# Half-height low-part query weights in the attention scores, and two slots for the attention output

## The chip, the cores and the metric

The program runs on one core of one Trainium2 chip. The metric is the time of one execution on the device in microseconds (us). The kernel before took 3859.62 us, the median of 3 runs (3858.7 to 3862.11).

## The reference, cut to what matters

The program is one layer of a decoder for a prompt of 2048 tokens and for 8 samples of 8 new tokens each. A layer norms its input, projects it, runs two mixers side by side (sparse attention with 8 query heads and 2 key/value heads of width 64, and a state-space layer), mixes their outputs, and ends in an MLP of width 4096. The change touches one product of the prompt's attention: queries times keys.

```python
def sparse_attend(q, kg, vg, valid):
    qg = q.reshape(B, Q, N_KV_HEADS, Q_PER_KV, HEAD_DIM).astype(jnp.float32)
    logits = jnp.einsum('bqngd,bqknd->bqngk', qg, kg.astype(jnp.float32)) * (HEAD_DIM ** -0.5)
    logits = jnp.where(valid[:, :, None, None, :], logits, NEG)
    p = jax.nn.softmax(logits, axis=-1)
    o = jnp.einsum('bqngk,bqknd->bqngd', p, vg.astype(jnp.float32))
```

`valid` marks the 256 keys that an indexer chose for each query. The kernel computes dense scores over all earlier keys and adds a mask.

## The kernel before, in words

**Numbers in two parts.** Where float32 accuracy is wanted at the speed of the faster format (`F32R`), a number x is held as a high part (x rounded to that format) and a low part (the rest). Queries lie in DRAM as `qh_d` and `ql_d`, keys as `kh_d` and `kl_d`. In the keys' on-chip tile `KS[:, kv]`, which is 128 partitions high, one half of the partitions holds the high part of key head kv and the other half its low part: high in partitions 0 to 63 for head 0, in 64 to 127 for head 1 (`load_keys`, L1425). The queries' tiles `qh` and `ql` hold the same 64 rows twice, once in each half, so that one product over 128 partitions gives query times (high key + low key). A block of scores is thus two matmuls that add up in one PSUM bank: `qh` against `KS` (L1590), then `ql` against `KS` (L1591). Both have weights of 128 rows by 128 columns and stream up to 512 columns of keys.

**Stages.** The prompt has 16 tiles of 128 queries, worked in four groups of four, s = 0 to 3. Before the attention of a group stands its selection (the search for the 256 best keys, mostly VectorE and ScalarE work). Group s has 32(s+1) steps of attention (`attend_step`, L1623), one for each bank of up to 512 keys of each head of each tile: 320 steps in all. One step on TensorE is, in this order:

- `turn_prob`: up to 4 transposes of probabilities (L1603), once ScalarE has raised them (L1908);
- `scores`: the two matmuls for a bank s+2 steps ahead (L1590, L1591);
- `values`: up to 4 products of turned probabilities with V into `po` (L1612; plain float32, two records each), for the bank two steps back;
- after the last bank of a tile, `turn_output`: 4 transposes of the normalised output `o` (L1620).

The other engines follow: VectorE adds the mask to the scores and takes the running maximum (`mask_scores`, L2263, L2269), ScalarE takes the exponential over the whole head (L1908) and copies the transposes out of PSUM (L1902), VectorE normalises a finished tile from `po` into `o` (`output`, L2249).

**Order.** One list, `plan`, gives the order of all units of work, and every engine walks it. It puts the steps of a group's attention between units of the MLP of the group before: `U` (up projection, L1532) and `D` (down projection, L1564). The samples' attention lies beside group 0. The indexer's products (L1580) are in the selection stages; their weights are only 64 rows high.

**Loads.** `load_query` (L1357) loads the queries of one tile and one key head with four DMAs of 128 KB on SyncE's queue: `qh` and `ql`, each into both halves. For the first tile of a group both heads are loaded at unit `AB`, at the start of the attention stage, and the masks behind them; for the other tiles the loads run ahead. TensorE waits at L1586 for all loads of that head.

**Space.** `qh`, `ql`, the masks `mk`, `prob`, `pT`, `o` and the rest lie one behind the other in one region of each partition (L1089 to L1098).

Of the kernel before, what the change touches and what calls it, by code (L numbers as in the profile page):

```python
# [8 lines left out]
F32 = mybir.dt.float32  # L9
F32R = mybir.dt.float32r  # L10
# [4 lines left out]
P = 128  # L15
# [11 lines left out]
HD = 64  # L27
NH, NKV, NIH = 8, 2, 4
QPK = NH // NKV
# [391 lines left out]
class Count:  # L421
# [9 lines left out]
    def wait(self):  # L431
        self.eng.wait_ge(self.sem, self.n)
# [350 lines left out]
def blend(nc, A, ident, par):  # L783
# [136 lines left out]
    def stream(g):  # L920
        out = [("u", g, j) for j in range(4)]
        for m in range(ND - 2):
            out += [("d", g, 2 * m), ("d", g, 2 * m + 1), ("u", g, 2 * m + 4), ("u", g, 2 * m + 5)]
        return out + [("d", g, c) for c in range(NU - 4, NU)]
# [4 lines left out]
    for g in range(NG):  # L929
        for x in [("wo", g, h, k) for h in range(2) for k in range(8)] + stream(g):  # L930
            if x[0] == "wo":
                mine, slot_of[x], turn_of[x] = (x[3],), x[3], 2 * g + x[2] + 1
            else:
                n = stream(g).index(x)
# [72 lines left out]
    piece_no, index_bank, n, m = {}, {}, 0, 0  # L1007
# [11 lines left out]
    head_no, score_no, turn_no, prob_no, bank_of, n = {}, {}, {}, {}, {}, 0  # L1019
    for s, ts in enumerate(ATTEND):  # L1020
        j = 0
        for t in ts:
            for h in range(NH):
                head_no[t, h] = len(head_no)
                for b in range(banks(t)):
                    score_no[t, h, b] = prob_no[t, h, b] = n
                    bank_of[s, j] = t, h, b
                    n, j = n + 1, j + 1
# [17 lines left out]
    with ExitStack() as ctx:  # L1046
# [4 lines left out]
        KS = ctx.enter_context(nc.sbuf_tensor("KS_sb", [P, NKV, SEQ], F32R))  # L1051
# [7 lines left out]
        def place_at(n, s, d=F32, size=-1):  # L1059
            t = nc.alloc_sbuf_tensor_at(n + "_b", s, d, offset=at[0])  # L1060
            n = size if size >= 0 else int(np.prod(s[1:])) * (2 if d == BF16 else 4)
            at[0] += n + -n % 32
            return t
# [22 lines left out]
        best = place_at("best", [P, 6])  # L1086
        end_s = at[0]
        at[0] = side
        qh, ql = (place_at(n, [P, NKV, QPK, P], F32R) for n in ("qh", "ql"))  # L1089
        mk = place_at("mk", [P, 2, SEQ], BF16)  # L1090
        prob = place_at("prob", [P, 2, SEQ])
        pT = place_at("pT", [P, 3, 4, P])
        o = place_at("o", [P, NH, HD])
        aT = place_at("aT", [P, 2, 4, P])
        mx = place_at("mx", [P, 2, 4])
        nmx = place_at("nmx", [P, 2])
# [1 line left out]
        rinv = place_at("rinv", [P, NH])  # L1098
# [17 lines left out]
        kv = place_at("kv", [P, SLOTS, 2, PPC, 2, P])  # L1116
# [54 lines left out]
        def split_after(x):  # L1171
# [16 lines left out]
        sc = [pst(f"sc{i}", [P, 512]) for i in range(2)]  # L1188
        tr = [pst(f"tr{i}", [P, 512]) for i in range(2)]
        po = pst("po", [P, NH, HD])  # L1190
# [14 lines left out]
        q_ld, m_ld = [sem("q_ld0_"), sem("q_ld1_")], [sem("m_ld0_"), sem("m_ld1_")]  # L1205
        sc_full, sc_free, nmx_ok, prob_ok, tr_full, tr_free, pT_used, o_ok, mz_ok = (
            sem(x) for x in ("sc_full", "sc_free", "nmx_ok", "prob_ok", "tr_full", "tr_free", "pT_used", "o_ok", "mz_ok"))
# [59 lines left out]
        with nc.Block() as block:  # L1267
            @block.sync
            def _(sp):
# [87 lines left out]
                def load_query(t, kv):  # L1357
                    if t:
                        sp.wait_ge(sc_full, score_no[t - 1, QPK * kv + QPK - 1, banks(t - 1) - 1] + 1)
                    rows = slice(HD * kv, HD * kv + HD)  # L1360
                    for z in range(2):
                        for dst, name in ((qh, "qh_d"), (ql, "ql_d")):
                            sp.dma_start(dst[HD * z:HD * z + HD, kv].bitcast(F32), A[name][t, rows]).then_inc(q_ld[kv], 16)

                def load_mask(t):
                    if t < first:
# [29 lines left out]
                def attend_step(s, j):  # L1396
                    if j > 0 and (s, j) in bank_of and bank_of[s, j][1:] == (0, 0):
                        if bank_of[s, j][0] % 4 < 3:
                            load_mask(bank_of[s, j][0] + 1)
                    if (s, j + ahead(s)) in bank_of:  # L1400
                        t, h, b = bank_of[s, j + ahead(s)]
                        if (h, b) == (QPK, 0) and t % 4 < 3:
                            load_query(t + 1, 0)
                        if (h, b) == (0, 0) and t % 4:
                            load_query(t, 1)
                    if tile_at(s, j - 5) is not None:
                        store_output(tile_at(s, j - 5))
# [40 lines left out]
                for u in plan:  # L1448
# [22 lines left out]
                    elif u[0] == "AB":  # L1471
                        n = len([t for ts in SELECT[:u[1] + 1] for t in ts])
# [15 lines left out]
            def _(pe):  # L1488
# [94 lines left out]
                def scores(t, h, b):  # L1583
                    kv, a = divmod(h, QPK)
                    if a == b == 0:
                        pe.wait_ge(q_ld[kv], 64 * (t + 1))  # L1586
                    i, w = score_no[t, h, b], part_w(width(t), 512, b)
                    wait(pe, sc_free, i - 1)
                    cols = slice(512 * b, 512 * b + w)
                    pe.matmul(sc[i % 2][:, 0:w], qh[:, kv, a, :], KS[:, kv, cols], start=True, stop=False)  # L1590
                    pe.matmul(sc[i % 2][:, 0:w], ql[:, kv, a, :], KS[:, kv, cols], start=False, stop=True).then_inc(sc_full, 1)  # L1591

                def turn_bank(key):
                    n = turn_no[key]
                    wait(pe, tr_free, n - 1)
                    return tr[n % 2]
# [19 lines left out]
                def turn_output(t):  # L1616
                    pe.wait_ge(o_ok, t + 1)
                    x = turn_bank(("o", t))
                    for f in range(4):
                        mm = pe.transpose(x[:, f * P:(f + 1) * P], o[:, 2 * f:2 * f + 2, :].rearrange("p h d -> p (h d)"), ident[:])  # L1620
                    mm.then_inc(tr_full, 1)

                def attend_step(s, j):  # L1623
# [349 lines left out]
            def _(pool):  # L1973
# [51 lines left out]
                def causal(z, t, ok):  # L2025
                    d = z[:, t * P:(t + 1) * P]
                    pool.affine_select(out=d, in_=d, compare_op=ALU.is_ge, fill=NEG, base=0, pattern=[[-1, P]],
                                       channel_multiplier=1).then_inc(ok, 1)

                def select_part(s, p, k):  # L2030
                    ts = SELECT[s]
                    if p < len(ts) and k == (len(pieces(ts[p])) - 1) * piece_step(p) + 1:
                        t = ts[p]
                        pool.wait_ge(comb_ok, piece_no[t, NIH - 1, halves(t) - 1])
                        causal(score[:, turn_s[t] % 3, :], t, causal_ok)

                def sample_part(u):
                    sample_loads(pool, "pool", u)
                    if u[0] == "GL":
                        k, (i, f) = u[1], divmod(u[1], 4)  # L2040
                        n = BLOCKS[i][1]
                        pool.wait_ge(gate_ok, k + 1)
                        if i >= 2:
                            pool.wait_ge(so_st[i % 2], 64 * (i // 2))
                        pool.tensor_tensor(sob[:, i % 2, f, 0:n, :].rearrange("p n l -> p l n"), zb[:, i % 2, f, :, 0:n],
                                           gate[:, k % 2, 0:n * CH].rearrange("p (l n) -> p l n", l=CH), ALU.mult).then_inc(so_ok, 1)
                    if u == ("SI", NC):
                        pool.memset(qz[:], 0.0).then_inc(sprep, 1)
                        pool.memset(aTs[:], 0.0).then_inc(sprep, 1)
                        pool.wait_ge(ss_ld, 16 * (5 + DECB))  # L2050
                        pool.tensor_copy(rep[:], rep32[:]).then_inc(sprep, 1)
                        pool.wait_ge(sprep, 3)
                        for n in range(NKV):
                            rows = slice(HD * n, HD * n + HD)
                            pool.tensor_copy(qz[rows, :, n], q16[rows, :, 0:NS].rearrange("p a (b t) -> p b a t", t=DECT)).then_inc(sprep, 1)
                        pool.wait_ge(sprep, 5)

                for u in plan:
                    if u[0] in SAMPLE:
                        sample_part(u)  # L2060
                    elif u[0] == "S":
                        select_part(*u[1:])
                    elif u == ("AB", 0):
                        pool.wait_ge(q_ld[0], 64)
                        pool.memset(mk[:], 0.0).then_inc(mz_ok, 1)
                        pool.wait_ge(mz_ok, 1)
                        for t in range(2):
                            causal(mk[:, t, :], t, mz_ok)
                    elif u[0] not in ("A", "AB"):
                        feed_part(u)  # L2070

            @block.vector
            def _(dve):
# [169 lines left out]
                def output(t):  # L2243
                    dve.wait_ge(prob_ok, head_no[t, NH - 1] + 1)
                    c.step(dve.reciprocal(rinv[:], rsum[:, t % 2, :]))
                    dve.wait_ge(pT_used, prob_no[t, NH - 1, banks(t) - 1] + 1)
                    if t:
                        dve.wait_ge(tr_full, turn_no["o", t - 1] + 1)
                    dve.tensor_tensor(o[:], po[:], rinv[:, :, None].to_broadcast([P, NH, HD]), ALU.mult).then_inc(o_ok, 1)  # L2249

                def mask_scores(t, h, b):
                    n, i, w = head_no[t, h], score_no[t, h, b], part_w(width(t), 512, b)
# [228 lines left out]
```

## Time and profile before

| | |
|---|---|
| median of 3 runs | 3859.62 us |
| the profiled execution | 3862.11 us |
| its span (first to last instruction) | 3860.4 us |
| TensorE busy | 3103.5 us |
| VectorE, ScalarE, GpSimd busy | 2157.8, 1849.5, 1270.2 us |
| mean granted TensorE clock | 0.895 |

"PE" is TensorE's matmuls, "PEld" its weight loads, DVE is VectorE, ACT ScalarE, POOL GpSimd, SP SyncE (SPq is its queue of DMA issues). A line number such as L1591 is the line of the kernel before. Consecutive matmuls overlap in the records: the time that one costs is the distance from its start to the next start, not its duration. The chain of work that ended last lies for 37% of the span on PE, 21% on DVE, 13% on issue (time in which an engine waited for nothing that the profile shows), 6% on ACT.

### The profile page before, as it was taken

The numbers are of one execution on the slowest core, as the hardware profiler recorded it, in microseconds if no ns is written. First come the engines' busy times: TensorE is split into PE (matmuls) and PEld (weight loads), VectorE is DVE, ScalarE is ACT, GpSimd is POOL, SyncE is SP. The second block draws the span as 40 slices with busy tenths as digits, with TensorE's granted clock in tenths as the row PEclk, the third lists the DMA queues.
The fourth block names the chain that finished last, engine by engine and source line by source line (L and its number), as shares of the span: only waits on it lengthen the run. The fifth ranks groups of instructions, "written<-read, shape, count | busy, mean of one in ns | idle before, by whom it ended". The sixth has DMA issues, their size and how long they took to land.

```text
span 3860.4 us, 47305 instructions
## 1 busy us (share of the span) xinstructions
PE 3103.5 (80%) x15388; PEld 2432.5 (63%) x15388; DVE 2157.8 (56%) x4196; ACT 1849.5 (48%) x3065; POOL 1270.2 (33%) x1134
## 2 busy tenths in 40 slices
PE   7996536347678789886788998767788999889997
PEld 6885422114555678655567886555666888668885
DVE  4434943962357774367887433677786443543333
ACT  3332324612456645565664556655654554433333
POOL 1334501212013451243255113422464111334554
PEclk9998777668788899998889999988888999989998
DMA  4444245436232232124223111242222110432222
GB/s 159 140 139 168 48 145 129 106 110 197 99 109 63 68 97 71 52 68 145 80 70 93 53 42 62 67 146 71 67 77 83 52 53 30 169 102 82 77 82 74
DMA packets 201425, 361.56 MB, mean 94 GB/s; under 512 B 56202, under 2 KB 113612, under 8 KB 199740
## 3 DMA queue, kind: packets, MB, share of 16 engines
q1 hardware_dynamic: 182652, 332.01, 27.0%
q0 software_dynamic: 9312, 18.14, 1.5%
q10 hardware_dynamic: 9216, 8.39, 0.7%
q8 instruction: 124, 2.03, 0.2%
q14 instruction: 121, 0.99, 0.1%
HBM read 298.64 MB, written 67.01 MB: 95 GB/s over the span
## 4 chain that ended last, share of the span: by engine, by line
PE 37%; DVE 21%; issue 13%; ACT 6%; POOL 4%; DMA 2%; SPq 1%; ACTq 1%; POOLq 0%; DVEq 0%
PE r L1564 9%; PE r L1532 8%; PE po L1612 4%; DVE junk_v_b L2232 3%; PE tr L1603 3%; PE r L1505 3%; DVE trial_b L2184 3%; POOL acc_b L1998 3%; DVE dn_b L2079 2%; DVE up_b L2079 2%; PE sc L1591 1%; PE sc L1590 1%; ACT junk_a_b L1873 1%; PE r L1675 1%; ACT dn_b L1768 1%
## 5 line engine op out<-in xcount | busy, mean ns | idle before, releaser
L1564 PE MATMUL r<-dn_b,h_b 128*128 128x512 f32 x2880 | 765.0, 423 | 176.8 <-ACT part_b L1824 83.9
L1564 PEld LDWEIGHTS r<-dn_b,h_b 128*128 128x128 f32 x2880 | 573.7, 204 | 353.2 <-ACT part_b L1824 101.4
L1998 POOL TENSOR_TENSOR acc_b<-acc_b,part_b 128x512 f32<-128x512 f32 x375 | 514.0, 1390 | 561.5 <-ACT part_b L1824 561.2
L1532 PE MATMUL r<-x_hi_b,up_b 128*128 128x512 f32 x2048 | 660.6, 396 | 6.4 <-DVE x_lo_b L2098 4.2
L1873 ACT ACTIVATE junk_a_b<-score_b,trial_b 128x384 int8<-128x384 f32 (+13 forms) x266 | 348.1, 1308 | 303.2 <-DVE trial_b L2184 291.5
L1532 PEld LDWEIGHTS r<-x_hi_b,up_b 128*128 128x128 f32 x2048 | 389.5, 190 | 103.5 <-issue 13.9
L1979 POOL TENSOR_TENSOR hr_b<-hr_b 128x512 f32<-128x512 f32 x128 | 146.4, 1144 | 807.8 <-ACT hr_b L1811 807.8
L1532 PE MATMUL r<-x_lo_b,up_b 128*128 128x512 f32 x1024 | 402.8, 393 | 0.0
L1824 ACT ACTIVATE part_b<-r 128x512 f32<-128x512 f32 x390 | 224.0, 593 | 237.3 <-PE r L1564 159.3
L2079 DVE TENSOR_TENSOR dn_b<-raw_b,dn_b 128x1024 fp32r<-128x1024 f32 x120 | 170.5, 1421 | 238.3 <-ACT dn_b L1768 237.3
L1612 PEld LDWEIGHTS po<-V_sb,pT_b 128*128 128x128 f32 x2176 | 287.9, 193 | 23.0 <-issue 3.1
L2079 DVE TENSOR_TENSOR up_b<-raw_b,up_b 128x1024 fp32r<-128x1024 f32 x136 | 193.5, 1423 | 191.4 <-ACT up_b L1768 190.8
L1902 ACT ACTIVATE pT_b<-tr 128x512 f32<-128x512 f32 (+3 forms) x320 | 168.8, 527 | 257.5 <-PE tr L1603 255.8
L1612 PE MATMUL po<-V_sb,pT_b 128*128 128x64 f32 x2176 | 280.5, 269 | 3.7 <-DVE o_b L2249 3.3
L2232 DVE TENSOR_SCALAR_CACHE_REDUCE junk_v_b<-score_b,trial_b 128x384 bf16<-128x384 f32 (+13 forms) x182 | 267.9, 1472 | 1.3
L1987 POOL TENSOR_TENSOR h_b<-hr_b,h_b 128x512 fp32r<-128x512 f32 x128 | 224.0, 1750 | 132.3 <-ACT h_b L1840 132.3
L2263 DVE CUSTOM_DVE_ANT_0 prob_b<-sc,mk_b,mx_b 128x512 f32<-128x512 f32 (+3 forms) x192 | 124.9, 651 | 254.7 <-PE sc L1591 254.1
L1532 PEld LDWEIGHTS r<-x_lo_b,up_b 128*128 128x128 f32 x1024 | 195.2, 191 | 39.1
L1603 PE MATMUL tr<-ident_sb,prob_b 128*128 128x128 f32 x1088 | 179.7, 281 | 33.1 <-ACT prob_b L1908 32.3
L1908 ACT ACTIVATE prob_b<-prob_b,nmx_b 128x128 f32<-128x128 f32 (+15 forms) x128 | 153.9, 1203 | 94.6 <-DVE nmx_b L2269 93.1
L2263 DVE CUSTOM_DVE_ANT_0 prob_b<-sc,mk_b 128x512 f32<-128x512 f32 (+3 forms) x128 | 82.1, 642 | 197.0 <-PE sc L1591 169.6
L2184 DVE SCALAR_TENSOR_TENSOR trial_b<-trial_b,turn_b 128x1 int32<-128x1 int32 x434 | 173.1, 399 | 14.9
(385 smaller groups left out, 5707.5 us busy)
## 6 DMA issues: line engine op xcount, KB each, us to landing
raw_b<-w_up SPq DMA_DIRECT2D x128, 512.0 KB, 3.7
raw_b<-w_down SPq DMA_DIRECT2D x128, 512.0 KB, 3.5
raw_b<-w_out SPq DMA_DIRECT2D x64, 256.0 KB, 3.1
kv_b<-kv_pages SPq DMA_DIRECT2D x96, 128.0 KB, 3.8
kv_b<-kv_pages POOLq DMA_DIRECT2D x96, 128.0 KB, 3.8
x_tok_sb<-x_all SPq DMA_DIRECT2D x17, 512.0 KB, 4.4
xT_sb<-xT_all SPq DMA_DIRECT2D x17, 512.0 KB, 4.8
kic<-kidx_d SPq DMA_DIRECT2D x4, 2048.0 KB, 8.4
```

Of the source, the lines that this page charges most:

```text
L1532: mm = pe.matmul(x[:], wt[:, c], y[:, k], start=k == n == 0, stop=(k, n) == (KD - 1, 2))
L1564: mm = pe.matmul(x[:], f[:, tok], w[:, col], start=c == n == 0, stop=(c, n) == (KQ - 1, 2))
L1603: mm = pe.transpose(x[:, (k - 4 * b) * P:(k - 4 * b + 1) * P], prob[:, n % 2, k * P:(k + 1) * P], ident[:])
L1612: mm = pe.matmul(po[:, h, :], pT[:, prob_no[t, h, b] % 3, k - 4 * b, :], R["V"][:, k, n:n + HD], start=k == 0, stop=k == t)
L1824: act.activation(dst, ring[bank_no[key] % RING][:], ACT.Copy).then_inc(free_act, 1)
L1873: act.activation(junk_a[:, 0:width(t)], score[:, n % 3, 0:width(t)], ACT.Sign, bias=trial[:, 0:1].bitcast(F32), accum_out=count[:, 0:1]).t ...
L1987: pool.tensor_tensor(z, s, a.bitcast(F32), ALU.subtract).then_inc(h_lo_ok, 1)
L1998: pool.tensor_tensor(dst, dst, part[:, add_no[key] % 2, :], ALU.add).then_inc(add_pool, 1)
L2079: dve.tensor_tensor(lo, raw_of(x), hi.bitcast(F32), ALU.subtract).then_inc(lo_ok, 1)
L2184: ins = dve.scalar_tensor_tensor(out=trial[:, new], in0=trial[:, now], scalar=as_int(flip), in1=turn[:, k:k + 1], op0=ALU.bitwise_xor, op1 ...
L2232: c.step(dve.tensor_scalar(junk_v[:, 0:width(t)], score[:, turn_s[t] % 3, 0:width(t)], trial[:, lower_trial(t)].bitcast(F32), 0.0, ALU.is_ ...
L2263: dve.tensor_tensor_reduce(out=prob[:, n % 2, 512 * b:512 * b + w], in0=sc[i % 2][:, 0:w], in1=mk[:, t % 2, 512 * b:512 * b + w], scale=1. ...
```

## The change

`ql` shrinks from a tile for both key heads in both halves to one of half the size: head 0's rows lie in partitions 0 to 63, head 1's in 64 to 127. Each half is loaded once, so `load_query` issues three DMAs in place of four, and the waits count 48 in place of 64. The low-part matmul takes only those 64 partitions of its weights and of `KS`, where the high part of the key lies: its product is low query times high key; low query times low key is no longer computed. The space goes to a second slot of `o`, and VectorE's write of `o` for tile t waits for the turning of tile t-2 in place of t-1.

```diff
-        qh, ql = (place_at(n, [P, NKV, QPK, P], F32R) for n in ("qh", "ql"))
+        qh, ql = place_at("qh", [P, NKV, QPK, P], F32R), place_at("ql", [P, QPK, P], F32R)
...
-        o = place_at("o", [P, NH, HD])
+        o = place_at("o", [P, 2, NH, HD])
...
                     for z in range(2):
-                        for dst, name in ((qh, "qh_d"), (ql, "ql_d")):
-                            sp.dma_start(dst[HD * z:HD * z + HD, kv].bitcast(F32), A[name][t, rows]).then_inc(q_ld[kv], 16)
+                        sp.dma_start(qh[HD * z:HD * z + HD, kv].bitcast(F32), A["qh_d"][t, rows]).then_inc(q_ld[kv], 16)
+                    sp.dma_start(ql[rows].bitcast(F32), A["ql_d"][t, rows]).then_inc(q_ld[kv], 16)
...
-                        pe.wait_ge(q_ld[kv], 64 * (t + 1))
+                        pe.wait_ge(q_ld[kv], 48 * (t + 1))
+                    rows = slice(HD * kv, HD * kv + HD)
...
                     pe.matmul(sc[i % 2][:, 0:w], qh[:, kv, a, :], KS[:, kv, cols], start=True, stop=False)
-                    pe.matmul(sc[i % 2][:, 0:w], ql[:, kv, a, :], KS[:, kv, cols], start=False, stop=True).then_inc(sc_full, 1)
+                    pe.matmul(sc[i % 2][:, 0:w], ql[rows, a, :], KS[rows, kv, cols], start=False, stop=True).then_inc(sc_full, 1)
...
-                        mm = pe.transpose(x[:, f * P:(f + 1) * P], o[:, 2 * f:2 * f + 2, :].rearrange("p h d -> p (h d)"), ident[:])
+                        mm = pe.transpose(x[:, f * P:(f + 1) * P], o[:, t % 2, 2 * f:2 * f + 2, :].rearrange("p h d -> p (h d)"), ident[:])
...
-                        pool.wait_ge(q_ld[0], 64)
+                        pool.wait_ge(q_ld[0], 48)
...
-                    if t:
-                        dve.wait_ge(tr_full, turn_no["o", t - 1] + 1)
-                    dve.tensor_tensor(o[:], po[:], rinv[:, :, None].to_broadcast([P, NH, HD]), ALU.mult).then_inc(o_ok, 1)
+                    if t >= 2:
+                        dve.wait_ge(tr_full, turn_no["o", t - 2] + 1)
+                    dve.tensor_tensor(o[:, t % 2], po[:], rinv[:, :, None].to_broadcast([P, NH, HD]), ALU.mult).then_inc(o_ok, 1)
```

TensorE's instructions in the attention of group 3, two steps in the changed kernel (`tr` are transposes, `sc` scores, `po` values; from L1588 on its line numbers are one higher than those of the kernel before):

```order
 L1604 MATMUL tr<-ident_sb,prob_b 128x128 x4
 L1591 MATMUL sc<-KS_sb,qh_b 128x512
 L1592 MATMUL sc<-KS_sb,ql_b 128x512
 L1613 MATMUL po<-V_sb,pT_b 128x64 x4
 L1604 MATMUL tr<-ident_sb,prob_b 128x128 x4
 L1591 MATMUL sc<-KS_sb,qh_b 128x512
 L1592 MATMUL sc<-KS_sb,ql_b 128x512
```

The order and number of TensorE's instructions are the same as before; the shapes here are those of the results, which stay, while the weights of the `ql` row are 64 rows high now. It stands between instructions that use all 128 rows.

SyncE's queue at the start of group 0's attention, before:

```order
 L1394 DMA m_d<-tie_b 128x512
 L1363 DMA qh_b<-qh_d 64x512
 L1363 DMA ql_b<-ql_d 64x512
 L1363 DMA qh_b<-qh_d 64x512
 L1363 DMA ql_b<-ql_d 64x512
 L1363 DMA qh_b<-qh_d 64x512
 L1363 DMA ql_b<-ql_d 64x512
 L1363 DMA qh_b<-qh_d 64x512
 L1363 DMA ql_b<-ql_d 64x512
```

and in the changed kernel:

```order
 L1394 DMA m_d<-tie_b 128x512
 L1362 DMA qh_b<-qh_d 64x512 x2
 L1363 DMA ql_b<-ql_d 64x512
 L1362 DMA qh_b<-qh_d 64x512 x2
 L1363 DMA ql_b<-ql_d 64x512
```

One DMA of each four is gone, for every tile and key head; what stands behind them on the queue moves up by as many.

## Rows read from the trace of the kernel before

**Rows 1.** The page, part 1: busy time and share of the span.

```profile
PE 3103.5 (80%) x15388; PEld 2432.5 (63%) x15388; DVE 2157.8 (56%) x4196; ACT 1849.5 (48%) x3065; POOL 1270.2 (33%) x1134
```

**Rows 2.** Stretches of attention, groups 0 to 3: length, busy time by engine, clock.

```profile
core 0: us, PE busy (x) PEld busy (x) DVE busy (x) ACT busy (x) POOL busy (x), PEclk, DMA share, GB/s
923.00:1008.00 85.00, 72.31 (x550) 54.88 (x545) 29.77 (x130) 42.09 (x112) 8.58 (x16) 0.86 0.40 121
1429.00:1564.00 135.00, 129.39 (x873) 115.36 (x874) 59.71 (x177) 77.39 (x148) 18.91 (x14) 1.00 0.22 68
2089.00:2310.00 221.00, 208.62 (x1403) 186.58 (x1404) 91.03 (x249) 112.25 (x185) 27.34 (x20) 0.99 0.18 55
2954.00:3249.00 295.00, 278.84 (x1900) 249.99 (x1901) 119.46 (x317) 152.54 (x229) 37.01 (x28) 0.99 0.15 46
```

**Rows 3.** TensorE's groups by shape: weights rows*columns, streamed shape, count.

```profile
L1591 PE MATMUL sc<-KS_sb,ql_b 128*128 128x512 f32 x224 | 88.7, 396 | 0.0
...
L1580 PE MATMUL sc<-kiT_sb,qi_b 64*128 64x512 f32 x124 | 73.9, 727 | 9.6 <-DMA qi_b<-qi_d 8.7 <-ACT relu_b L1888 0.9
...
L1591 PE MATMUL sc<-KS_sb,ql_b 128*128 128x128 f32 x32 | 9.4, 292 | 0.0
```

**Rows 4.** Timeline, a step of group 2 (start, duration): matmuls, then weight loads.

```profile
2247.28 0.47 PE L1590 MATMUL sc<-KS_sb,qh_b 128*128 128x512 f32 x1
2247.59 0.39 PE L1591 MATMUL sc<-KS_sb,ql_b 128*128 128x512 f32 x1
...
2247.82 0.89 PE L1612 MATMUL po<-V_sb,pT_b 128*128 128x64 f32 x7
...
2247.59 1.08 PEld L1612 LDWEIGHTS po<-V_sb,pT_b 128*128 128x128 f32 x8
```

**Rows 5.** Timeline, an index product between up projections: matmuls, then weight loads.

```profile
1183.06 0.39 PE L1532 MATMUL r<-x_hi_b,up_b 128*128 128x512 f32 x1
...
1183.38 0.69 PE L1580 MATMUL tr<-kiT_sb,qi_b 64*128 64x512 f32 x1
...
1184.34 0.48 PE L1580 MATMUL tr<-kiT_sb,qi_b 64*128 64x384 f32 x1
...
1184.66 0.48 PE L1580 MATMUL tr<-kiT_sb,qi_b 64*128 64x384 f32 x1
1185.07 0.50 PE L1532 MATMUL r<-x_hi_b,up_b 128*128 128x512 f32 x1
...
1183.38 0.29 PEld L1580 LDWEIGHTS tr<-kiT_sb,qi_b 64*128 64x128 f32 x2 [0.35 <-issue]
...
1185.07 0.19 PEld L1532 LDWEIGHTS r<-x_hi_b,up_b 128*128 128x128 f32 x1 [0.54 <-issue]
```

**Rows 6.** Waits of TensorE in the four stretches: us, times, longest.

```profile
PE tr L1603 <- ACT prob_b L1908: 6.7, 4, 3.9
...
PE tr L1603 <- ACT prob_b L1908: 3.0, 5, 1.2
...
PE sc L1590 <- DMA ql_b<-ql_d: 9.3, 1, 9.3
PE tr L1603 <- ACT prob_b L1908: 9.3, 19, 1.2
...
PE tr L1603 <- ACT prob_b L1908: 11.6, 21, 1.4
```

**Rows 7.** Chain that ended last, from a head's last scores to its transposes.

```profile
2178.54 0.13 PE sc L1591
...
2181.03 0.66 PE tr L1603 x4
```

**Rows 8.** The start of group 2: an issue on SyncE's queue, then the chain.

```profile
2085.03 0.60 SPq L1363 DMA_DIRECT2D qh_b<-qh_d  x1
...
2085.66 4.21 DMA ql_b<-ql_d
```

**Rows 9.** Who waited for L1620, the turning of `o` (us, times).

```profile
  ACT aT_b L1895: 23.1, 13
```

## The prediction, written before the changed kernel was run

> **What bounds the kernel now.** I read the page's busy times first, then the busy times by stretch, the waits of TensorE in each stretch, and the timeline at single instructions. The page says that PE is the busiest engine, 3103.5 of 3860.4 us [rows 1]. That is an average. The change acts only in the four stretches of attention, so the question is what bounds those. There PE is busy 72.3 of 85, 129.4 of 135, 208.6 of 221 and 278.8 of 295 us, while DVE and ACT are busy less than 55% [rows 2]; the clock is full or nearly so in groups 1 to 3. PE bounds them: of 736 us in all, it is idle for 736 - 689.2 = 46.8. Whatever PE takes longer in a step is paid in full, unless it falls on a step in which PE waits anyway. The largest such wait is that for the exponentials (L1603 for `prob_b`): 6.7 + 3.0 + 9.3 + 11.6 = 30.6 us in 49 waits [rows 6]. After the stretches nothing can give the time back, since every engine walks the same list and the next selection starts behind the attention.
>
> **The low product: fewer rows, same time.** The `ql` matmul streams as many columns as before. In the step of group 2 it goes from its start to the next product in 2247.82 - 2247.59 = 0.23 us [rows 4], and the height of the weights is not in that number: the columns are. So half the rows take nothing off. There are 320 of these, 224 with 512 columns and 32 each with 384, 256 and 128 (8 heads times 4 last banks of each width; the first and the last are shown) [rows 3].
>
> **What half the rows add.** Now the weights that follow each other have different heights: 128 rows (`qh`), 64 (`ql`), 128 (V products). The kernel before has such neighbours in one place that can be read, the index products of 64 rows between up projections of 128 [rows 5].
> - In. The last product of 128 rows starts at 1183.06. Its follower of the same height would start streaming 0.23 later, at 1183.29, its weights having been loaded beside it. In the trace the weight load starts only at 1183.38, "idle 0.35, issue": nothing the profile shows held it. And the product that starts with it lasts 0.69, where it would be 0.59 with its weights in place (its like with 384 columns ran 0.48 and took 0.32 from start to start, which is 0.11 for each 128 columns), so it streams from about 1183.48. Price 1183.48 - 1183.29 = 0.19 us.
> - Out. The last index product starts at 1184.66 and takes what its like took before it, 1184.66 - 1184.34 = 0.32, so it ends its stream at 1184.98. The next weights load from 1185.07, and their product lasts 0.50 against 0.39 for the one before the change of height: it streams from 1185.18. Price 0.20 us.
>
> Either way the array first runs empty (about 0.10), then loads weights that nothing covers (about 0.10). At equal height this does not happen, even where the format changes from the fast one to plain float32: the weights of the V product are on their way at 2247.59, the very time at which the `ql` product starts [rows 4]. So the height is what costs. The Trainium skill, "TensorEngine Tiling (Array Packing)", section "Key Properties", says that changing the tiling mode drains the engine; the trace agrees, with 0.09 to 0.10 us of empty array on both sides [rows 5]. The Trainium skill, same title, section "Theoretical Speedup", promises up to 2x for a contraction of 64 or less; what that would do here is rival 4.
>
> Each score bank gets one change in and one out: 0.19 + 0.20 = 0.39; from which I take 0.01, because a normal neighbour costs that beyond its stream. At 128 columns the stream (0.05 us at full clock) is shorter than a weight load (some 0.11), so that part of the load was in the open before and the two changes add less, 0.30. PE's own time grows by 288 x 0.38 + 32 x 0.30 = 109.4 + 9.6 = 119 us. By group, with 32, 64, 96 and 128 steps of which 8 are narrow: 11.5, 23.7, 35.8 and 48.0.
>
> **What of it is covered.** In the chain of waits, a head's last scores start at 2178.54 and its transposes at 2181.03 [rows 7]: 2.5 us through DVE and ACT, in which PE works off the rest of its step and one more step, then waits. The changed kernel has more PE work in that time: the change out behind these scores (0.19) and both changes of the next step (0.38), so a wait shrinks by up to 0.57. Group 0 has 4 waits (at most 2.3 us), group 1 has 5 with 3.0 us of which the longest is 1.2 (about 2), group 2 has 19 with a mean of 0.49 (about 8 of 9.3), group 3 has 21 with a mean of 0.55 (about 10 of 11.6) [rows 6]. Together 22 us. In group 0, besides, some score products are followed by the samples' products, whose weights have yet another shape, so that the change out was paid already: I take off 2 us.
>
> **Loads.** One of four DMAs per load goes. On SyncE's queue one takes from 2085.03 to 2085.66, 0.63 us [rows 8]. Behind tile 0 of each group the loads are early, so that only the four stage starts count: there PE waits for the last `ql` load (9.3 us in group 2 [rows 6]; it is issued at 2085.66 and takes 4.2 us to land [rows 8]), and it will be issued 0.63 earlier. 4 x 0.63 = 2.5 us, and up to 0.6 more where the masks, which stand two DMAs behind, decide: 3 us gained. The 4 MB less (32 DMAs of 128 KB) matter nowhere else: DMA share in these stretches is 0.15 to 0.40 [rows 2].
>
> **The second slot of `o`.** What it takes away is DVE's wait for the turning of the tile before. That turning stands two steps behind DVE's write, and the next write is at least 8 steps later; in the trace only ACT waited for it [rows 9]. Worth 0. The waits that there are at a tile's end are PE's for DVE through `po`, which has one copy still. Space and alignment: the region is as long as before, `mk`, `prob` and `pT` move down by 2 KB: 0.
>
> **Sum.** 119 - 22 - 2 - 3 = +92 us. The profiled execution took 3862.1 us, 1.7 beyond its span, and stands 2.5 above the median shown; 3859.6 + 92 = 3952 us, 2.4% slower.
>
> **Bounds.** Below: all of PE's 46.8 us idle time in the stretches covers something: 119 - 47 - 3 = +69, 3929 us. Above: nothing is covered, 119 - 3 = +116, 3976 us. The price per change is read from neighbours of plain float32 in the index product; the `ql` product has the fast format, which no 64-row product here has. Its price could be nothing (first rival) or, in a stretch at the lower clock level of 1.2 GHz, double (an estimate, by the ratio of the clocks).
>
> **Rivals.**
> 1. *No price.* The array would keep one mode because `qh` and `ql` share a bank and format, or the half-height weights load under the `qh` stream. Then the time is -3 us, 3857, no change that shows. Against it: the wait in [rows 5] comes between instructions of one engine, with no semaphore named, on entry and on exit alike. 7%.
> 2. *One price of two.* If only leaving or only entering costs, PE grows by 60; about 14 are covered: 60 - 14 - 3 = +43, 3903 us. For it: formats differ from the measured case. Against it: both sides measure alike. 7%.
> 3. *The clock falls.* An array that empties twice per step could be granted less clock. Group 0, with more gaps, has 0.86 against 1.00 and 0.99 [rows 2]. If groups 1 to 3 fell from 0.99 to 0.90, their 617 us of busy PE would grow by about a tenth, 60 us: +152, 4012 us. Against it: PE stays near saturated. 8%.
> 4. *Faster.* The half-height product uses half the array. If what follows could load or run in the other half at once, its 0.23 us would vanish from PE: 320 x 0.23 = 74 us, less what then waits for DVE and ACT, about -50, 3810 us. It decides where a `ql` product's successor starts less than 0.23 us after it. Against it: both neighbours take all 128 rows, so no half is free for them, and [rows 5] shows successors starting later, not earlier. 3%. (This is what the Trainium skill's "up to 2x", cited above, would make of this kernel; no run here shows it yet.)
>
> **How the numbers follow.** The forecast, two prices per score bank mostly paid, has 75%. I give 3920 to 3985 us: it holds the forecast with both bounds (3929 to 3976) and some error of the price (0.36 to 0.42 per step is -6 to +12 us), and leaves out the rivals, 25%, of which the edge of rival 2 and a small fall of the clock are partly inside. No change means within 0.2% (8 us), about what a measurement of this kernel can tell: 7% from rival 1. Faster 3%, slower 90%.
>
> **What would show it.** In the changed kernel's timeline of group 2 or 3: the `ql` weight load starts about 0.3 us after its `qh` product begins to stream and not under it, the distance from a `ql` product to the V product behind it grows from 0.23 to about 0.41 us, with the weight load of the first V product no longer at the `ql` product's start. The stretches lengthen by about 8, 20, 27 and 37 us. The waits for `prob_b` drop from 30.6 to below 12 us. On SyncE's queue three DMAs per load. DVE's write of `o` starts no earlier relative to the last V product. I am wrong in the main step if the `ql` weights still load under the `qh` product, and in the cover if the stretches grow by clearly more or less than these.

## The result and the profile after

The changed kernel takes 3966.8 us, the median of 4 runs (3959.6 to 3976.1), against 3859.2 us for the kernel before (4 runs, 3854.6 to 3862.1): a ratio of 1.0285, 95% interval 1.0269 to 1.0301. It is 2.85% slower, 104 to 116 us. The forecast was 3952 us, within 3920 to 3985.

The page of the changed kernel, part 1 and TensorE's clock:

```profile
span 3961.5 us, 47273 instructions
...
PE 3229.5 (82%) x15388; PEld 2447.5 (62%) x15388; DVE 2167.9 (55%) x4196; ACT 1850.8 (47%) x3065; POOL 1266.4 (32%) x1134
...
PEclk9997768577889889988899999988898999989998
```

PE is 126 us busier with the same 15388 matmuls [rows 1]; the instructions that are gone are DMA issues. Next the four stretches of attention of the changed kernel, each from its first to its last score product (length, busy time by engine, granted clock, DMA share, GB/s):

```profile
922.50:1022.80 100.30, 90.84 (x545) 60.58 (x544) 29.79 (x130) 42.37 (x112) 8.61 (x16) 0.78 0.30 95
1438.10:1596.60 158.50, 156.02 (x871) 121.47 (x871) 62.76 (x177) 78.51 (x148) 18.27 (x14) 0.95 0.17 52
2129.80:2374.70 244.90, 242.60 (x1403) 188.34 (x1403) 91.67 (x249) 112.56 (x185) 25.57 (x20) 0.99 0.14 45
3020.20:3349.50 329.30, 325.85 (x1899) 251.85 (x1899) 120.74 (x317) 152.82 (x229) 35.53 (x28) 0.98 0.12 38
```

Cut the same way, the stretches before were 84.6, 133.5, 219.9 and 293.9 us long. They grew by 15.7, 25.0, 25.0 and 35.4, together 101.1 us, and the span by 3961.5 - 3860.4 = 101.1: the whole loss lies in them. (The parts between them moved too, the one behind group 0 from 422.1 to 415.3 us and the one behind group 1 from 526.5 to 533.2, but in sum by nothing.) VectorE, ScalarE and GpSimd had nearly the same busy time there as before, VectorE 3.1 us more in group 1 at most. PE's idle time fell from 731.9 - 687.4 = 44.5 us (46.8 in the slightly longer stretches of [rows 2]) to 833.0 - 815.3 = 17.7 us. What also changed is the clock: 0.78 against 0.86 in group 0, 0.95 against 1.00 in group 1.

One step of group 2 in the changed kernel, matmuls and then weight loads:

```profile
2302.74 0.47 PE L1591 MATMUL sc<-KS_sb,qh_b 128*128 128x512 f32 x1
2303.14 0.49 PE L1592 MATMUL sc<-KS_sb,ql_b 64*128 64x512 f32 x1
2303.57 0.55 PE L1613 MATMUL po<-V_sb,pT_b 128*128 128x64 f32 x3
...
2303.14 0.18 PEld L1592 LDWEIGHTS sc<-KS_sb,ql_b 64*128 64x128 f32 x1 [0.24 <-issue]
2303.56 0.19 PEld L1613 LDWEIGHTS po<-V_sb,pT_b 128*128 128x128 f32 x1 [0.24 <-issue]
```

This answers [rows 4]. The `ql` product starts 0.40 us behind `qh` in place of 0.31, together with its weight load and not behind it, so it lasts 0.49 in place of 0.39. The V product starts 0.43 us behind it in place of 0.23, again together with its weight load, which before began as early as the `ql` product. Both idle spells of the weight loads are "issue": no semaphore. That is the picture of [rows 5], now ahead of all 320 `ql` products and, but for a few, behind them.

TensorE's waits in the four stretches of the changed kernel (us in total, times, longest):

```profile
PE tr L1604 <- ACT prob_b L1909: 6.2, 3, 3.9
PE sc L1591 <- DMA ql_b<-ql_d: 2.3, 1, 2.3
...
PE tr L1604 <- ACT prob_b L1909: 1.6, 2, 0.8
...
PE sc L1591 <- DMA ql_b<-ql_d: 8.8, 1, 8.8
PE tr L1604 <- ACT prob_b L1909: 1.2, 2, 1.0
...
PE tr L1604 <- ACT prob_b L1909: 1.5, 1, 1.5
```

The waits for the exponentials fell from 30.6 us in 49 [rows 6] to 10.5 us in 8. Part of what was idle time goes into changes of height now.

### The profile page after: what moved, and what is told of

Read it like the earlier page. It is cut to its first block, busy times and chain, and to the rows that moved or that the text cites. A ratio compares the mean times of both kernels' runs of the same rounds, so it can differ in the third digit from the quotient of the medians.

```text
span 3961.5 us, 47273 instructions
## 1 busy us (share of the span) xinstructions
PE 3229.5 (82%) x15388; PEld 2447.5 (62%) x15388; DVE 2167.9 (55%) x4196; ACT 1850.8 (47%) x3065; POOL 1266.4 (32%) x1134
## 4 chain that ended last, share of the span: by engine, by line
PE 42%; DVE 20%; issue 11%; ACT 6%; POOL 3%; DMA 2%; SPq 1%; ACTq 1%; POOLq 0%; DVEq 0%
PE r L1564 9%; PE r L1532 8%; PE po L1613 7%; PE r L1505 3%; PE tr L1604 3%; DVE junk_v_b L2233 3%; PE sc L1592 3%; DVE trial_b L2185 3%; POOL acc_b L1999 2%; DVE dn_b L2080 2%; DVE up_b L2080 2%; PE sc L1591 2%; ACT junk_a_b L1874 1%; ACT dn_b L1769 1%; PE r L1676 1%
## 5 line engine op out<-in xcount | busy, mean ns | idle before, releaser
L1564 PE MATMUL r<-dn_b,h_b 128*128 128x512 f32 x2880 | 767.6, 424 | 174.9 <-ACT part_b L1825 84.7
L1613 PE MATMUL po<-V_sb,pT_b 128*128 128x64 f32 x2176 | 314.0, 285 | 1.7 <-DVE o_b L2250 1.4
L1613 PEld LDWEIGHTS po<-V_sb,pT_b 128*128 128x128 f32 x2176 | 272.1, 194 | 66.7 <-issue 53.8
L1604 PE MATMUL tr<-ident_sb,prob_b 128*128 128x128 f32 x1088 | 181.0, 283 | 12.5 <-ACT prob_b L1909 11.7
L375 PE MATMUL pp<-w_hi_sb,xT_hi_sb 128*128 128x512 f32 (+2 forms) x512 | 178.9, 349 | 5.9 <-ACT w_raw_sb L203 5.9
```

The costliest lines, as they stand in the source:

```text
L375: mm = pe.matmul(pp[j][:, 0:b - a], x[:, t % 2, k, :], w[:, k, a:b], start=n == 0, stop=n == 3 * KD - 1)
L1564: mm = pe.matmul(x[:], f[:, tok], w[:, col], start=c == n == 0, stop=(c, n) == (KQ - 1, 2))
L1604: mm = pe.transpose(x[:, (k - 4 * b) * P:(k - 4 * b + 1) * P], prob[:, n % 2, k * P:(k + 1) * P], ident[:])
L1613: mm = pe.matmul(po[:, h, :], pT[:, prob_no[t, h, b] % 3, k - 4 * b, :], R["V"][:, k, n:n + HD], start=k == 0, stop=k == t)
```

## The experiments

Ratios are against the kernel before, run on the same chip in the same job, with 95% intervals. The kernel before moved between 3854 and 3879 us over the jobs, so differences come from the ratios: 0.1% is 3.9 us.

**The height alone.**

```diff
-                    pe.matmul(sc[i % 2][:, 0:w], ql[:, kv, a, :], KS[:, kv, cols], start=False, stop=True).then_inc(sc_full, 1)
+                    rows = slice(HD * kv, HD * kv + HD)
+                    pe.matmul(sc[i % 2][:, 0:w], ql[rows, kv, a, :], KS[rows, kv, cols], start=False, stop=True).then_inc(sc_full, 1)
```

> The kernel before with one edit: the `ql` product takes 64 rows of its weights and of `KS`; four loads per head and tile and the one slot of `o` stay. Low query times low key is left out, as in the changed kernel. Theory (height): the 640 changes of height are the whole loss, so the time is that of the changed kernel plus the 3 us that the loads gave, 3960 to 3980 us. Rival (the rest of the change, its shifted addresses or its semaphores, causes part of it): clearly less, under 3940 us.

Measured: 3973.6 us, ratio 1.0274 (1.0250 to 1.0298), +106 us. The height alone gives the whole loss within the intervals; what else the change does is not to be seen beside it. (The profiled execution of this kernel is the slowest of its five, 3992.7 us.)

**The loads alone.**

```diff
-                        for dst, name in ((qh, "qh_d"), (ql, "ql_d")):
-                            sp.dma_start(dst[HD * z:HD * z + HD, kv].bitcast(F32), A[name][t, rows]).then_inc(q_ld[kv], 16)
+                        sp.dma_start(qh[HD * z:HD * z + HD, kv].bitcast(F32), A["qh_d"][t, rows]).then_inc(q_ld[kv], 16)
+                    sp.dma_start(ql[:, kv].bitcast(F32), A["ql_d"][t]).then_inc(q_ld[kv], 16)
```

with 48 in place of 64 in the two waits. One DMA of each four is gone, but the bytes are those of before, since the `ql` load fills both halves.

> The kernel before with only the loads changed: three DMAs in place of four, the `ql` load now one DMA over all 128 partitions, so that the other half of its weights holds the other key head's low parts in place of a copy (it meets the low part of the keys; both factors are low parts). The height stays 128. Theory (height): nothing is lost; the four stage starts come 0.63 us earlier each, -3 us, 3856 us, hardly to be told from no change. Rival (the loads or their order carry part of the loss): slower by more than 8 us.

Measured: ratio 0.9989 (0.9975 to 1.0003), 12 runs. The sign is that of the -3 us, but the interval holds no change; the loads cost at most 0.03%, and whether they gain is not settled.

**Both products of half height.**

```diff
-                    pe.matmul(sc[i % 2][:, 0:w], qh[:, kv, a, :], KS[:, kv, cols], start=True, stop=False)
-                    pe.matmul(sc[i % 2][:, 0:w], ql[:, kv, a, :], KS[:, kv, cols], start=False, stop=True).then_inc(sc_full, 1)
+                    rows = slice(HD * kv, HD * kv + HD)
+                    pe.matmul(sc[i % 2][:, 0:w], qh[rows, kv, a, :], KS[rows, kv, cols], start=True, stop=False)
+                    pe.matmul(sc[i % 2][:, 0:w], ql[rows, kv, a, :], KS[rows, kv, cols], start=False, stop=True).then_inc(sc_full, 1)
```

> The kernel before with both products of a score bank 64 rows high (`qh` and `ql` against the high half of the keys; query high times key low is left out too). There are 640 products of half height in place of 320, but the heights change as often as in the changed kernel: once in, before `qh`, and once out, behind `ql`. Theory (changes of height are priced): the time of the changed kernel, 3955 to 3985 us. Rival (each half-height product is priced by itself): twice the loss, 4050 us or more.

Measured: 3978.5 us, ratio 1.0286 (1.0261 to 1.0311), the changed kernel's. Twice the half-height products and the same loss: the products have no price of their own, the changes have. A step of it, matmuls and then weight loads:

```profile
2302.32 0.49 PE L1591 MATMUL sc<-KS_sb,qh_b 64*128 64x512 f32 x1
2302.66 0.39 PE L1592 MATMUL sc<-KS_sb,ql_b 64*128 64x512 f32 x1
2302.98 0.32 PE L1613 MATMUL po<-V_sb,pT_b 128*128 128x64 f32 x1
...
2302.32 0.18 PEld L1591 LDWEIGHTS sc<-KS_sb,qh_b 64*128 64x128 f32 x1 [0.17 <-issue]
2302.43 0.19 PEld L1592 LDWEIGHTS sc<-KS_sb,ql_b 64*128 64x128 f32 x1
```

Now it is the `qh` weights that wait for nothing named. The `ql` weights, of the same 64 rows, load at 2302.43, while the `qh` product streams, and their product lasts its 0.39 us again. The change in has moved one product up.

**The low product left out.**

```diff
-                    pe.matmul(sc[i % 2][:, 0:w], qh[:, kv, a, :], KS[:, kv, cols], start=True, stop=False)
-                    pe.matmul(sc[i % 2][:, 0:w], ql[:, kv, a, :], KS[:, kv, cols], start=False, stop=True).then_inc(sc_full, 1)
+                    pe.matmul(sc[i % 2][:, 0:w], qh[:, kv, a, :], KS[:, kv, cols], start=True, stop=True).then_inc(sc_full, 1)
```

> The kernel before without the `ql` product: low query times key is left out, PE has 320 products of 0.23 us and narrower fewer, about 70 us, and no change of height. It measures how far PE's time in the stretches of attention is the kernel's time, in the other direction. Theory (PE bounds the stretches): -35 to -65 us, the rest turns into longer waits for `prob_b` (30.6 us before). Rival (something beside PE, such as the chain through VectorE and ScalarE, bounds them): less than -15 us.

Measured: ratio 0.9874 (0.9851 to 0.9897), -49 us. PE has 224 x 0.23 + 32 x (0.17 + 0.12 + 0.11) = 64 us less to do (the 70 of the expectation were too high). In group 3 the waits for the exponentials grew from 11.6 us [rows 6] to

```profile
PE tr L1602 <- ACT prob_b L1907: 17.0, 21, 1.9
```

So PE bounds these stretches closely but not alone: of the 64 us taken from it about a quarter is not gained, and longer waits show where it went. Even left out altogether the low product would give 49 us; its changes of height cost more than twice that.

**The low product twice.** The added product, with `stop=False`, stands ahead of the one that is there.

```diff
+                    pe.matmul(sc[i % 2][:, 0:w], ql[:, kv, a, :], KS[:, kv, cols], start=False, stop=False)
                     pe.matmul(sc[i % 2][:, 0:w], ql[:, kv, a, :], KS[:, kv, cols], start=False, stop=True).then_inc(sc_full, 1)
```

> The kernel before with the full-height `ql` product done twice (the low part is added twice, so the scores are off by it): 320 products more, about 0.23 us each and less for the narrow ones, 70 us of PE time without any change of height. It tells what PE time costs when the array doesn't run empty for it. Theory: +70 less the covered waits (each grows shorter by up to 0.46 us, in all up to 19 us), +50 to +60 us; the share of the stretches at the lower clock stays as in the kernel before. Rival (PE time in these steps is worth more or less than itself): outside +40 to +75.

Measured: ratio 1.0144 (1.0123 to 1.0166), +56 us for the same 64 us of work, as expected. The clock in its first two stretches:

```profile
928.40:1015.30 86.90, 76.49 (x577) 58.69 (x575) 29.64 (x129) 41.80 (x111) 8.58 (x16) 0.86 0.39 119
1436.50:1578.50 142.00, 138.82 (x934) 124.68 (x934) 59.39 (x177) 77.03 (x147) 19.46 (x14) 1.00 0.22 66
```

0.86 and 1.00, as before the change. More work on a full array leaves the clock where it was.

**Half height in some groups.** Group 3 alone (`if t >= 12 else slice(0, P)` behind the rows of the first experiment), then groups 0 and 1 alone (`if t < 8`).

> The kernel before with the half-height `ql` product in group 3 alone (tiles 12 to 15: 128 of the 320 score banks, 256 of the 640 changes of height). Theory (each change has its price, less what waits cover): the loss of that group's stretch in the changed kernel, +35 us, a ratio of 1.009; the other stretches keep their lengths. Rival (one switch of the array's mode into a kernel-wide slower state, or a lower clock that lasts): more than +60 us.

Measured: ratio 1.0121 (1.0102 to 1.0140), +47 us; not the +60 of the rival, but above the +35. In the profiled execution, the lowest of its four (3898.0 us), the stretch of group 3 is 329.3 us long, the changed kernel's, and the other three are 84.7, 133.7 and 219.4, within 0.5 us those before: there the loss is 36 us of span, close to the +35 that was forecast. The timed runs had some 10 us more, and where is not shown.

> The kernel before with the half-height `ql` product in groups 0 and 1 alone (96 of 320 banks). By PE's records that is 37 us more PE time of which some 4 to 7 are covered: +31 us. In the profiles with half height everywhere these two stretches grew by 41 to 52 us, and TensorE was at the lower clock for 17 to 24 us of group 1 and 44 to 75 of group 0, against 0 and 24 before. Theory A (the lower clock comes with the changes of height): +40 to +55 us, with the longer low-clock time in both stretches. Theory B (the clock there was chance): +28 to +35 us, low-clock time as in the kernel before.

Measured: ratio 1.0128 (1.0113 to 1.0143), +49 us, in the range of theory A. Its first three stretches:

```profile
925.00:1027.80 102.80, 93.58 (x544) 61.64 (x543) 29.77 (x130) 42.35 (x112) 8.60 (x16) 0.75 0.32 100
1441.10:1599.50 158.40, 155.92 (x872) 121.28 (x870) 62.77 (x177) 78.51 (x148) 18.27 (x14) 0.95 0.20 58
2131.40:2351.50 220.10, 208.63 (x1403) 186.37 (x1403) 91.06 (x249) 112.30 (x185) 27.37 (x20) 0.99 0.18 55
```

Where the height changes, the clock is 0.75 and 0.95; where it doesn't, it is as before (0.99). It is this that speaks for theory A. The +49 alone says less, because the kernel with half height in group 3 was also some 10 us above what its stretches show: the two parts, with 25 us for group 2 from the profile, add up to 121 us, more than the 108 of the whole, and the difference is not explained.

**Two banks in a row, so that the heights change half as often.**

```diff
-                def scores(t, h, b):
...
+                def scores(*pair):
+                    for low in range(2):
+                        for t, h, b in pair:
...
-                    if (s, j + ahead(s)) in bank_of:
-                        scores(*bank_of[s, j + ahead(s)])
+                    n = j + ahead(s)
+                    if (s, n) in bank_of and n % 2 == 0:
+                        scores(bank_of[s, n], bank_of[s, n + 1])
```

> The changed kernel with two score banks per turn: `qh`, `qh`, then `ql`, `ql`, on every second step, so that the 320 half-height products stay and the changes of height fall from 640 to about 320 (the second `ql` of a pair has its own height ahead of it, and where a pair crosses from key head 0 to 1 its rows change but not its height). Theory (changes are priced): half of the loss comes back, 3900 to 3925 us. Rival (half-height products are priced, or the weights of different rows conflict): near the changed kernel, 3955 us or more.

Measured: 3900.1 us, ratio 1.0097 (1.0073 to 1.0121), +37 us. Half of the loss was to come back; two thirds did. The next experiment says why: pairs gain something by themselves.

**Pairs at full height**, on top of the changed loads, in the order `qh`, `ql`, `qh`, `ql`.

```diff
+                    n = j + ahead(s)
+                    if (s, n) in bank_of and n % 2 == 0:
+                        scores(bank_of[s, n], bank_of[s, n + 1])
```

> The kernel with only the loads changed (three DMAs, height 128 throughout), and on every second step the scores of two banks in a row. In the kernel before, the first product behind the transposes has its weight load partly in the open (the `qh` product starts 0.03 us behind the last transpose, but its follower 0.31 us behind it in place of 0.23: 0.08 us per step). With pairs that falls on 160 steps in place of 320: 160 x 0.08 = 13 us less PE time. Theory (PE time is the kernel's time in these stretches): -5 to -13 us against the kernel before, a ratio of 0.997 to 0.999. Rival (scores one step later or earlier change the waits for `prob_b` by more than they save): no change or slower.

Measured: 3839.1 us, ratio 0.9931 (0.9916 to 0.9945), -27 us against the kernel before, and 0.9931/1.0285 = 0.966 of the changed kernel. It beats both. The gain is twice what was expected. The saved 13 us are there: the second `qh` of a pair no longer loads its weights half in the open, and its follower starts 0.23 us behind it in place of 0.31. What was left out of the working is that every second bank is scored a step earlier, so that its exponential is ready sooner. TensorE's waits in group 3, where 11.6 us were spent on exponentials before [rows 6]:

```profile
PE tr L1604 <- ACT prob_b L1910: 1.2, 1, 1.2
```

In all four stretches these waits came to 14.0 us in place of 30.6. The two gains together are 30 us, close to the 27. With a pair at half height (the experiment above) both gains apply too, which leaves about 37 + 27 = 64 us for 320 changes, against 107 for 640. By this estimate each change costs its full 0.2 us there, since few waits are left that could cover it. I did not run pairs without the changed loads; those measured 0.9989 alone.

**One slot of `o`.**

```diff
-                    if t >= 2:
-                        dve.wait_ge(tr_full, turn_no["o", t - 2] + 1)
-                    dve.tensor_tensor(o[:, t % 2], po[:], rinv[:, :, None].to_broadcast([P, NH, HD]), ALU.mult).then_inc(o_ok, 1)
+                    if t:
+                        dve.wait_ge(tr_full, turn_no["o", t - 1] + 1)
+                    dve.tensor_tensor(o[:, 0], po[:], rinv[:, :, None].to_broadcast([P, NH, HD]), ALU.mult).then_inc(o_ok, 1)
```

> The changed kernel with one slot of `o` in place of two and the wait for the turning of tile t-1 back. Theory: the second slot buys nothing, since the turning is done steps before the next write; the time of the changed kernel, 3960 to 3980 us. Rival (the slot gave something back): slower than the changed kernel by 8 us or more.

Measured: 3965.5 us, ratio 1.0272 (1.0252 to 1.0292), the changed kernel's within the intervals. The second slot buys nothing that shows here. A kernel with both slots and full height wasn't run: the full `ql` and a second slot don't fit in the space together.

## Why the prediction was right, point by point

The time came out inside the range and 15 us above the forecast (3966.8 against 3952), for the forecast reason, with one term mis-sized above all: the clock, which the sum had at nothing.

- *What bounds the kernel.* Right. The whole loss of the profiled execution, 101.1 us, lies in the four stretches. With 64 us of work taken from PE the kernel got 49 faster, with 64 added 56 slower. One reading was off without harm: ScalarE was busy 77.39 of 135 us in group 1, 57% and not "less than 55%" [rows 2].
- *Half the rows, same time.* Right. In the kernel with both products at half height, the `ql` product, whose weights load in time, lasts as before (0.39 us), and no product started earlier for the free half of the array: rival 4 is out.
- *The price of a change.* Right in mechanism, 4% low. The change in moves the `ql` product's start by 0.09 us and lengthens it by 0.10 (0.49 against 0.39); the change out adds 0.20 between starts, less that 0.10, and 0.10 to the first V product (0.32 us, as in the kernel with both at half height, against 0.22 before). By the medians of the two traces at full clock, in ns, the three parts are (404 - 314) + (428 - 228) + (323 - 218) = 395 per bank of 512 columns, 0.395 us against the 0.38 taken; banks of 128 columns give 0.286 against 0.30. The sum is 288 x 0.395 + 32 x 0.286 = 123 us against 119. So the price read from plain float32 holds for the fast format too, which was the open point. "One price of two" is out, since both sides are in the timeline; so is "no price".
- *What waits cover.* 22 us forecast. The waits for exponentials fell by 20 us: 8.1 and 10.1 in groups 2 and 3, where 8 and 10 were forecast, and 0.5 and 1.4 in groups 0 and 1 in place of 2.3 and 2. The 2 us taken off for the samples' products were too much: only two of group 0's 32 `ql` products stand ahead of products with weights of yet another shape, at most 0.4 us.
- *The loads.* 3 us forecast. PE's waits for the `ql` loads at the stage starts fell from 16.5 to 11.7 us in the profiled executions; but that doesn't show a gain of the loads: with the loads alone changed these waits were 15.8, and 12.0 in the kernel with both products at half height and the old loads. By time, the loads alone gave -0.11% with an interval from -0.25% to +0.03%. Not settled, and small.
- *The second slot of `o`.* Worth nothing that shows, as forecast.
- *The clock.* This is the step that was mis-sized. The sum had no term for it, and rival 3 put it at 8% as a fall in groups 1 to 3. It fell, in part, and elsewhere: in groups 0 and 1. There the stretches grew by 15.7 and 25.0 us where the steps of the prediction give 7 (11.5 - 2.3 - 2) and 21.7, less 0.6 each for the load: 13 us too little. The missing time is PE's busy time, not its idle time: PE was busy 46 us more in these two stretches, where the corrected prices give 36 (11.8 - 0.4 + 24.4), and its idle time fell by 5.5 us, in sum what was forecast (less for the exponentials, more for the loads). Groups 2 and 3 grew by 25.0 and 35.4 against 27 and 37, so the profiled total is nearer to the forecast than its parts are. Forecast +92, profiled +101, timed +108 (104 to 116).

That the changes of height bring the lower clock is supported from three sides. How long TensorE ran at the lower level of 1.2 GHz follows from the granted clock: a stretch of 100.3 us at 0.78 has 44 us of it. In every profile with half-height products at each step of group 0 (the changed kernel, the height alone, both half, one slot, groups 0 and 1 alone) TensorE spent 44 to 75 us of that stretch at 1.2 GHz, and 17 to 24 us of group 1; in those with full height there (before, the loads alone, no low product, the low product twice, pairs at full height, half height in group 3 alone) 20 to 27 and 0 to 7; with half as many changes 34 and 0. Doing more full-height work did not do it. The profile with half height in groups 0 and 1 alone is the fastest of its four executions and has 51 us; the largest value is that of the height alone, whose profile is the slowest of its five. Its group 0:

```profile
934.30:1046.20 111.90, 103.48 (x546) 66.96 (x544) 29.83 (x130) 42.30 (x112) 8.58 (x16) 0.66 0.30 92
```

How many microseconds it costs is only worked out, as the remainder: about 10 us of PE's busy time in groups 0 and 1 of the profiled execution. The same sum is 2 to 3 us too high in each of the groups 2 and 3, so it is no finer than that. TensorE spent 44 - 24 + 17 = 37 us more at half the clock there, which could cost up to 19 us, an estimate that the remainder stays under. I have no experiment that holds the clock and changes the height. Nor is shown where the timed runs of the changed kernel, up to 3976 us, had more than the profiled one; their mean granted clock is lower where they are slower (0.887 at 3976.1, 0.891 at 3959.6), which fits.

## What to carry to other kernels

Before a product is cut to fewer rows, look at the heights of its neighbours: between weights of different height TensorE runs empty and then loads weights in the open, 0.2 us each way here, while fewer rows save no time at all. Filling the other half with values too small to matter (here the other head's low parts against the keys' low parts) cost nothing that shows; if heights must differ, put products of one height in a row. And in a stretch that one engine bounds, look at when its followers' inputs are asked for: asking for two at a time gave more (0.7%) than the smaller load did.

## What the runs showed of the hardware that I had not expected

- In group 0 and group 1 the granted clock was lower in every profile with changes of height at each step, though PE's busy share in the records was not. In group 0 PE was busy 90.8 of 100.3 us at 0.78 with changes of height, and 76.5 of 86.9 us at 0.86 in the kernel with the low product twice, which has none. The Trainium skill, "TensorE: Matmul & The Clock Gate", section "What's actually happening", ties the granted clock to how busy PE has been recently. By the busy share in the records this case would not agree; but they count a product that waits for its weights as busy (0.49 us in place of 0.39), and how much of an emptied array counts as idle no run here shows.
- The `qh` weight load behind the last transpose is half in the open in the kernel before (the product lasts 0.47 us in place of 0.39 [rows 4]), at equal height and with no wait. A pair of banks halves that.
